# Sample attention: key pages turned by VectorE in 32x32 blocks, dots on sixteen 32x32 tiles, and eight gate pieces and half a projection unit moved into the stage

## The edit

Key groups are no longer transposed by TensorE. VectorE transposes each group in place, as a 128 x 2048 operand, in blocks of 32x32. The dots are then made for two groups together by 64 matmuls, each with 32 rows (`part`), 32 columns (`hp`) and 256 columns of keys, so that sixteen 32x32 tiles of the array are addressed; the sum over a head's 64 dimensions and over both heads of a pair runs over `b`. The queries are laid out for this in `q_blk` (sixteen small DMAs issued by ScalarE and eight VectorE copies). ScalarE and VectorE no longer copy turned keys; ScalarE copies all turned probabilities. The key ring has 4 slots and is released by the dots, by twos; the value ring has 4 slots. Of the gate pieces 16 to 31, those from 24 on move from prompt attention into sample attention, where VectorE evicts and scales them; GpSimd no longer scales the last four gate units, and scales three quarters after they come back. The recurrence half of projection unit 0 is computed between the last value groups. In the parts of the diff on GpSimd's order, VectorE's order and TensorE's order only the new side is given, as the old one stands above.

```diff
-        K_RING, V_HERE, V_MORE, KPT = 3, 3, 4, 8
+        K_RING, V_HERE, V_MORE = 4, 2, 2
         V_RING = V_HERE + V_MORE
-        GATES_AT = (6, 0, 2, 4)
-        KP_BANK = (4, 5)
+        GATES_AT = (0, 6, 2, 4)
         LEFT = 2
-        kpT_at = mix_at + 1024
-        kpT, e = sb("kpT", [P, KPT, 512], at=kpT_at)
-        k_page, v_at = sb("k_page", [P, K_RING, 4, HA * DH], at=e)
+        rows_late, k_at = sb("rows_late", [P, 4 * P], BF16, at=mix_at)
+        k_page, e = sb("k_page", [P, K_RING, 4, HA * DH], at=k_at)
+        q_blk, v_at = sb("q_blk", [P, 4, 4, 2, 2, 2, 32], at=e)
         v_here, e = sb("v_here", [P, V_HERE, 4, HA * DH], at=v_at)
-        v_more, f = sb("v_more", [P, V_MORE, 4, HA * DH], at=n_at)
-        assert f <= raw_at
-        g_ring, _ = sb("g_ring", [P, 2, 2 * T], at=v_at)
-        g_last, _ = sb("g_last", [P, 2 * T], at=a_end)
+        v_more, f = sb("v_more", [P, V_MORE, 4, HA * DH], at=x_at)
+        k_new, f = sb("k_new", [P, 4, NS], at=f)
+        assert f <= free_at
...
-        IN_HEADS = 16
-        UNITS_IN_HEADS = IN_HEADS // 4
+        IN_HEADS, IN_PROMPT = 16, 24
...
+        def piece_bank(i):
+
+            return head_bank(i) if i < IN_HEADS else 6 if i == IN_HEADS else 7 if i < IN_PROMPT else 5
+
+        def key_slot(m):
+
+            return (m + 2) % K_RING
...
             def key_group(m):
-                pair, n = m // 8, m % 8
-                j = 4 * (2 * pair + n % 2) + n // 2
+                pair, i, e = m // 8, m % 8 // 2, m % 2
+                j = 4 * (2 * pair + i % 2) + 2 * (i // 2) + e
                 if m >= K_RING:
-                    pool.wait_ge(S("kp_turned"), 4 * (m - K_RING + 1))
-                pool.indirect_dma_start(out=k_page[:, m % K_RING, :, :].rearrange("p s d -> p (s d)"), out_offset=None,
+                    pool.wait_ge(S("kp_used"), (m - K_RING) // 2 + 1)
+                pool.indirect_dma_start(out=k_page[:, key_slot(m), :, :].rearrange("p s d -> p (s d)"), out_offset=None,
                                         in_=w["cache_k"].rearrange("a (r s) h d -> (a r) (s h d)", s=4),
                                         in_offset=bass.IndirectOffsetOnAxis(ap=kv_row[:, j:j + 1], axis=0)
-                                        ).then_inc(S(f"k_in{m % K_RING}"), 16)
+                                        ).then_inc(S(f"k_in{key_slot(m)}"), 16)
 
...
+                key_group(0)
+                key_group(1)
+                value_group(0)
+                value_group(1)
+                pool.memset(q_blk[:, :, :, :, :, :, :], 0.0).then_inc(S("q_zero"), 1)
+                for m in range(4):
+                    pool.wait_ge(S("pp_done"), LOWS_AFTER + m // 2)
+                    low_part(m)
+                pool.wait_ge(S("pv_done"), STEPS)
+                key_group(2)
+                key_group(3)
+                pool.wait_ge(S("q_blk_done"), 1)
+                pool.wait_ge(S("k_new_done"), 1)
+                value_group(2)
+                lows(at_unit["gate", 7])
+                key_group(4)
+                key_group(5)
+                value_group(3)
+                for m in range(6, 12):
                     key_group(m)
                 for pair in range(1, 4):
+                    for i in range(4):
+                        for m in range(8 * pair + 2 * i + K_RING, min(8 * pair + 2 * i + K_RING + 2, 32)):
+                            key_group(m)
+                        for m in range(8 * pair - 8 + 2 * i + V_RING, 8 * pair - 8 + 2 * i + V_RING + 2):
+                            value_group(m)
+                        if pair == 2 and i == 1:
+                            lows(at_unit["proj", 0])
+                        if pair == 3 and i == 1:
                             lows(at_unit["proj", 1])
+                for m in range(24 + V_RING, 32):
...
-                    if m:
-                        gate_out(IN_HEADS + m)
+                    if m % 2 and m < STEPS - 1:
+                        gate_out(IN_HEADS + m // 2 + 1)
...
+                    if m == 9:
+                        act.wait_ge(S("biased"), 1)
+                        for a in range(4):
+                            for b in range(4):
+                                act.dma_start(q_rep[32 * a:32 * a + 32, :, b, :],
+                                              qT[32 * b:32 * b + 32, :, 0:NS]).then_inc(S("q_rep_in"), 16)
...
+            def block_queries():
+                dve.wait_ge(S("q_zero"), 1)
+                dve.wait_ge(S("q_rep_in"), 16 * 16)
                 for hh in range(2):
                     for par in range(2):
                         at = par * 16 + hh * NQ
+                        for dh in range(2):
+                            ins = dve.tensor_copy(q_blk[:, :, :, par, hh, dh, at:at + NQ],
+                                                  q_rep[:, :, 2 * hh + dh, :].rearrange("p c (b two q) -> p two b c q", two=2, q=NQ)
+                                                  [:, par])
                 ins.then_inc(S("q_blk_done"), 1)
...
+                def keys(m):
+
+                    page = k_page[:, key_slot(m), :, :].rearrange("p s d -> p (s d)")
+                    dve.wait_ge(S(f"k_in{key_slot(m)}"), 16 * (m // K_RING + 1))
+                    dve.transpose(page, page).then_inc(S("kp_turned"), 1)
+
+                def maxima(pair):
+                    dve.wait_ge(S("kp_used"), 4 * pair + 4)
                     if pair:
                         dve.wait_ge(S("att_exp"), STEPS + pair)
-                    link(dve.tensor_reduce(stat[:, at:at + 1], flat[:, 512 * first:512 * (first + banks)], AX_X, ALU.max))
-
...
+                def gate_out(i):
+
+                    if i % 4 == 3:
+                        dve.wait_ge(S("unit_done"), at_unit["gate", i // 4] + 1)
+                    else:
+                        dve.wait_ge(S("half_done"), 3 * (i // 4) + i % 4 + 1)
+                    dve.wait_ge(S(f"head_stored{i % 3}"), 16 * (i // 3))
+                    dve.tensor_tensor(g_piece(i), ps[:, piece_bank(i), 0:HT], rms[:, i % 2 * HT:i % 2 * HT + HT],
+                                      ALU.mult).then_inc(S("gate_out"), 1)
...
+                for m in range(8):
+                    keys(m)
+                    if m % 2:
+                        o_scale(m // 2)
+                    if m in (3, 5, 7):
+                        gate_out(IN_PROMPT + m // 2 - 1)
                 for pair in range(1, 4):
                     maxima(pair - 1)
+                    keys(8 * pair)
                     if pair >= 2:
                         rows_out(pair - 2)
+                    gate_out(IN_PROMPT + 2 * pair + 1)
+                    keys(8 * pair + 1)
                     inverse(pair - 1)
+                    for m in range(8 * pair + 2, 8 * pair + 8):
+                        keys(m)
+                        if m == 8 * pair + 3 and pair >= 2:
+                            heads_out(pair - 2)
+                        if m == 8 * pair + 5 and pair < 3:
+                            gate_out(IN_PROMPT + 2 * pair + 2)
...
-                    if IN_HEADS + 1 + m < PIECES:
-                        gate_piece(IN_HEADS + 1 + m, (0, 1))
+                    if m % 2 == 0 and m < STEPS - 2:
+                        gate_piece(IN_HEADS + 1 + m // 2, (0, 1))
...
-                def turn(m):
-
-                    if m % 4 == 0:
-                        pe.wait_ge(S(f"k_in{m // 4 % K_RING}"), 16 * (m // 4 // K_RING + 1))
-                    if m >= 2:
-                        pe.wait_ge(S("kpT_odd" if m % 2 else "kpT_even"), m // 2)
-                    for j in range(4):
-                        ins = pe.transpose(ps[:, KP_BANK[m % 2], j * P:(j + 1) * P],
-                                           k_page[:, m // 4 % K_RING, j, P * (m % 4):P * (m % 4) + P], ident)
-                    ins.then_inc(S("kp_turned"), 1)
-
-                def dots(pair, n):
-                    kc, par, g = n // 2, n % 2, 8 * pair + n
-                    if n == 0 and pair:
+
+                def biases(pair):
+
+                    if pair:
                         pe.wait_ge(S("att_exp"), STEPS + pair)
                         pe.wait_ge(S("sp_exp1"), pair)
-                    if par == 0:
-                        mine = slice(NS * (kc // 2), NS * (kc // 2) + NS)
-                        pe.matmul(ps[:, kc, :], rows_b[mine, pair * P:(pair + 1) * P],
-                                  bias_s[mine, 512 * (kc % 2):512 * (kc % 2) + 512],
-                                  start=True, stop=False, skip_group_check=True)
-                    pe.wait_ge(S("kpT_even"), 2 * g + 2)
-                    pe.wait_ge(S("kpT_odd"), 2 * g + 2)
-                    for hp in range(4):
-                        ins = pe.matmul(ps[32 * hp:32 * hp + 32, kc, :], q_blk[:, pair, hp, par, :],
-                                        kpT[:, (4 * g + hp) % KPT, :], start=False, stop=par == 1, skip_group_check=True)
```

(123 more changed lines are left out.)

179 lines of the change are left out of this document (57 added, 122 removed).

## The computation

```python
def sample_attention(layer, cache_k, cache_v, cache_idx_k, page_table, q, k, v, iq, ik, iw, pos):
    ...
    return indexed_sparse_attention(q, iq, iw, pos, ik_all, kv_gather)

def mixer_block(...):
    (q, k, v, iq, ik, iw, hq, hf, hi, hg, ga, gb) = jnp.split(h @ w_in, IN_OFFSETS, axis=-1)
    ...
    merged = jax.nn.sigmoid(ga) * (attn @ w_proj_attn) + jax.nn.sigmoid(gb) * (o.reshape(B, T, WIDTH_B) @ w_proj_hgrn)
    return merged @ w_out, k, v, ik, s_new
```

## Baseline

| what | value |
|---|---|
| measured time, median of 3 | 1610.72 us |
| profiled execution, its span | 1608.0 us |
| PE busy | 1546.5 us (96%) |
| PEld busy | 1427.7 us (89%) |
| DVE busy | 1108.3 us (69%) |
| ACT busy | 641.7 us (40%) |
| POOL busy | 634.8 us (39%) |
| DMA, mean over the span | 127 GB/s |
| first key transpose on PE | 919.4 us |
| last matmul on value pages begins | 1090.4 us |

### Profiler output for the unedited kernel

How to read it: one execution, slowest core, us unless ns; L and a number is a source line. 1 busy time by engine, 2 the same in 40 slices (tenths; PEclk the granted TensorE clock), 3 DMA queues, 4 the chain that set the end, 5 groups by cost and what they waited for, 6 DMA issues and landing times. The chain is left out here.

```text
span 1608.0 us, 30555 instructions
## 1 busy us (share of the span) xinstructions
PE 1546.5 (96%) x12306; PEld 1427.7 (89%) x12309; DVE 1108.3 (69%) x1685; ACT 641.7 (40%) x1173; POOL 634.8 (39%) x495
## 2 busy tenths in 40 slices
PE   9899999999999999999999889998998999999998
PEld 7899999999967999988887656668998999999998
DVE  7998877783316789896957443446578988778742
ACT  5455444443354234332244433322244544444431
POOL 4253444446521345512133423345433444444441
PEclk9999999999989999998999999999999999999999
DMA  7133332233611232224243488996222233323322
GB/s 194 54 85 99 93 109 83 83 103 108 206 53 42 68 108 80 79 71 120 77 132 130 159 333 342 420 368 248 87 79 60 73 99 105 93 75 91 109 78 70
DMA packets 195755, 203.67 MB, mean 127 GB/s; under 512 B 6928, under 2 KB 182096, under 8 KB 187168
## 3 DMA queue, kind: packets, MB, share of 16 engines
q1 hardware_dynamic: 175712, 107.91, 23.6%
q0 software_dynamic: 12256, 77.93, 12.6%
q10 hardware_dynamic: 7648, 15.89, 2.6%
HBM read 187.21 MB, written 14.30 MB: 125 GB/s over the span
## 5 line engine op out<-in xcount | busy, mean ns | idle before, releaser
L2296 PE MATMUL ps<-b_lo,w_hi 128*128 128x288 f32 x1064 | 313.7, 295 | 6.4 <-ACT snap L964 3.1
L2298 PE MATMUL ps<-b_hi,w_hi 128*128 128x288 f32 x1064 | 315.5, 296 | 0.0
L711 POOL TENSOR_TENSOR w_lo<-raw,w_hi 128x512 fp32r<-128x512 f32 x114 | 173.8, 1532 | 240.9 <-DVE sum_f L1477 124.6
L696 POOL TENSOR_TENSOR w_lo<-raw,w_hi 128x512 fp32r<-128x512 f32 (+1 forms) x122 | 168.5, 1413 | 248.0 <-ACT w_hi L897 247.9
L897 ACT ACTIVATE w_hi<-raw 128x512 fp32r<-128x512 f32 (+4 forms) x265 | 201.8, 765 | 106.4 <-PE ps L2171 82.1
L2171 PE MATMUL ps<-hid_hi,w_hi 128*128 128x288 f32 x704 | 209.6, 298 | 0.0
L2169 PE MATMUL ps<-hid_lo,w_hi 128*128 128x288 f32 x704 | 208.4, 296 | 0.0
L2170 PE MATMUL ps<-hid_hi,w_lo 128*128 128x288 f32 x704 | 208.1, 296 | 0.0
L2296 PEld LDWEIGHTS ps<-b_lo,w_hi 128*128 128x128 f32 x1064 | 199.8, 188 | 8.3 <-ACT w_hi L897 3.7
L2298 PEld LDWEIGHTS ps<-b_hi,w_hi 128*128 128x128 f32 x1064 | 200.1, 188 | 0.0
L703 POOL TENSOR_TENSOR w_lo<-raw,w_hi 128x512 fp32r<-128x512 f32 x112 | 133.7, 1204 | 155.9 <-ACT w_hi L897 155.0
(11 more groups left out here) (364 smaller groups left out, 3675.4 us busy)
## 6 DMA issues: line engine op xcount, KB each, us to landing
raw<-in_ffn_w_gate SPq DMA_DIRECT2D x44, 512.0 KB, 4.0
raw<-in_ffn_w_up SPq DMA_DIRECT2D x44, 512.0 KB, 5.3
raw<-in_w_in SPq DMA_DIRECT2D x22, 1024.0 KB, 5.3
raw<-in_ffn_w_down SPq DMA_DIRECT2D x48, 384.0 KB, 3.4
gates<-scratch_g ACTq DMA_DIRECT2D x4, 1152.0 KB, 10.0
raw<-in_ffn_w_down SPq DMA_DIRECT2D x16, 256.0 KB, 3.0
raw<-in_w_out SPq DMA_DIRECT2D x4, 1024.0 KB, 5.3
scratch_x<-xT ACTq DMA_DIRECT2D x1, 2304.0 KB, 11.7
```

The source lines that it names most:

```text
L696: ins = pool.tensor_tensor(raw_unit(u, w_lo)[:, part], raw_unit(u, raw)[:, part], hi_unit(u)[:, part].bitcast(F32), ALU.subtract)
L711: pool.tensor_tensor(raw_part(u, m, w_lo), raw_part(u, m, raw), in_four(hi_block(u, b)).bitcast(F32), ALU.subtract).then_inc(S("w_lo_done" ...
L2296: pe.matmul(dst, hi[:, i * P:(i + 1) * P], x_lo, start=begin, stop=False, skip_group_check=True)
L2298: ins = pe.matmul(dst, hi[:, i * P:(i + 1) * P], x_hi, start=False, stop=end, skip_group_check=True)
```

## Measured

The kernel now needs 2.0% more time.

The kernel became slower: 1644.07 us (median of 4 runs, 1638.54 to 1648.78) against 1612.52 us before (4 runs); the ratio is 1.0196, 95% interval 1.0167 to 1.0226. The profiled execution of after has a span of 1645.9 us, 37.9 us above that of before.

A forecast was written before the change was run, and what follows sets the result against it. DMA was to bound sample attention: prompt attention 17 us shorter, then from 902 us 150 us for 60 groups plus 28 us gaps and tail, ending at 1080 instead of 1098; 17 us won, 1594 us, range 1575 to 1615.

The forecast's parts named there:

- the last step of the sum: End of sample attention with the recurrence half: 1080 us where before it was at 1098, counted as 17 us won.
- TensorE then has room in the stage, and the DMA sets it: Sample attention: 71.9 us of key transposes leave TensorE, so page fetches at the full rate, 2.5 us a group, bound it.
- 17 to 67 us for the dots: Sample attention: guess for 1024 small matmuls replacing 33.7 us of dots, by whether sixteen or four tiles run together.
- 178 (902 to 1080): Sample attention from 902 us: about 60 groups, 150 us at full rate, plus 28 us for gaps and tail.
- The price of VectorE's transposes: Sample attention: 32 transposes on VectorE put at 73 us, against 44 us of copies that fall away.
- My strongest way to a slower kernel: Sample attention: transposes take twice 2.29 us, each pair a serial loop of fetch, transpose and dots; 1622 us; slower given 0.17.
- Prompt attention loses 25 us of work ... 17 us: Prompt attention: eight gate pieces, 25 us, leave; less filler and query DMAs holding ScalarE cut the gain to 17 us.
- The recurrence half moved in, 6.3 us off the projections: Recurrence half of a projection unit, 6.3 us, moves into sample attention from behind, hidden in its gaps and tail.
- The gate pieces in the stage: Eight pieces of 3.1 us, 25 us, move from prompt attention into sample attention, where TensorE was to have room.
- the shorter rings: Sample attention: rings of 4 and 4 slots, for 3 and 7, cost gaps; gaps and tail together counted 28 us.

## Afterwards

### Why the prediction was wrong

The forecast was 1594 us, 17 us won; measured were 1644.07 against 1612.52 us, ratio 1.0196. The 17 us were all to come from a shorter prompt attention; the stage behind it was to last as long as before (the last step of the sum, 1098 less 1080, gives 18 and not 17). In the two profiled executions, 37.9 us apart, the miss is 54.9 us: 24.7 in the stage of sample attention, 14.6 in prompt attention, 10.1 in the projections, 5.5 ahead of all three.

**The main cause: TensorE ran out of instructions.** The change replaces 71.9 us of transposes and 33.7 us of dots, few and wide, by 1024 small fp32 matmuls; with their weight loads and the pieces that moved in, sample attention ran 7142 TensorE instructions instead of 4073. They come by DMA in blocks of 256 (16.4 KB), beside the key and value pages that the stage fetches. In the later pairs blocks stood about 6 us apart, and TensorE was idle 31.6 us for nothing but the next instruction (0.7 us before); 30.9 us of that lie between the softmax of the first pair and that of the last (pairs 1 to 3), a stretch that became 19.0 us longer. With half as many dot instructions over the same columns and all pages, these waits fell to 2.3 us, that stretch became 12.2 us shorter and the kernel took 1627.05 us. With all instructions and a quarter of the columns the dots' busy time fell by 25.6 us and the kernel stayed at 1644.41 us. With most value pages not fetched the waits fell to 17.9 us and the kernel took 1611.08 us, part of that from other waits. The lower clock of the stage (0.90, 1.00 before) isn't the main cause: with half the instructions it was 0.88, and the kernel was 17 us faster all the same.

The Trainium skill, "Runtime: NRT & Kernel Launch", section "Instruction fetch mechanics", says that instructions come in blocks of 16 KiB, 256 of them, and that the cost of crossing a block's edge is mostly hidden. The block's size agrees with the 28 packets of 0.46 MB; hidden it isn't here, where the edges cost 31.6 us.

**"TensorE then has room in the stage, and the DMA sets it": the step that failed.** TensorE had room in busy time: 29.28 of 40 us from 1000 to 1040 us, 38.01 before. But the waits for instructions took that room, and the DMA engines moved 352 GB/s there, not 419. I counted TensorE's work in microseconds, 17 to 67 us for the dots, and 54.7 us came out; I never counted the instructions. The stage with the recurrence half took 203.9 us, where I had it at 178 (902 to 1080) and where before it took 179.2. With half as many dot instructions pairs 1 to 3 came close to the state that I had forecast: the DMA engines were busy 0.97 of the time there, at 394 GB/s.

**The price of VectorE's transposes: right.** 73 us forecast, 72.9 us measured, 2.30 us each. My strongest way to a slower kernel let them cost twice that and put the kernel at 1622 us, some 11 us above before, where 31.6 were measured. That cost didn't occur; only its other half, fetch, transposes and dots in series, was seen: freeing VectorE's queue of waits for TensorE shortened pair 0 from 43.8 to 37.3 us. But with that order the kernel took 1642.95 us, no clear gain, since pairs 1 to 3 then waited more for instructions.

**"Prompt attention loses 25 us of work ... 17 us": mis-sized.** It became 2.4 us shorter. Half of the gate pieces had gone, and with them what filled TensorE's waits: those for the scaled probabilities and for the turned ones rose from 6.8 us to 22.2 us. Before, then after (us in all, times, longest):

```profile
PE ps L2679 <- ACT probT_p L1257: 3.6, 2, 2.5
PE ps L2669 <- DVE prob_p L1937: 3.2, 3, 1.9
...
PE ps L2670 <- DVE prob_p L1926: 11.4, 8, 2.2
PE ps L2680 <- ACT probT_p L1248: 10.8, 9, 2.5
```

The granted clock, averaged over the stage, fell from 0.98 to 0.86. A gate matmul at a granted clock of 0.50, the lower of the two levels (1.2 and 2.4 GHz), is 0.24 us from the next, against 0.131 us at full clock. In the kernel after, start us and duration us, nine matmuls apart:

```profile
944.06 0.44 PE L2172 MATMUL ps<-n_hi,w_hi 128*128 128x288 f32 x1
...
946.22 0.44 PE L2172 MATMUL ps<-n_hi,w_hi 128*128 128x288 f32 x1
```

The sixteen query DMAs, which held ScalarE for 8.9 us, were the smaller part: issued by GpSimd instead, they left prompt attention at 93.1 us, 2.4 us less, where the runs that kept them on ScalarE lay at 94.7 to 95.9 us. That the chain and the clock hold the rest is read from the waits and wasn't tried by itself.

**The recurrence half moved in, 6.3 us off the projections: given back and more.** The projections behind it should have gone from 49.7 us, which already leave that half out, to no more than that; they took 59.8 us. GpSimd now scales three gate quarters (19.8 us) ahead of the low parts of a weight unit, and TensorE waited 8.1 us for these. With these low parts made before the last two quarters, and the query DMAs moved, the kernel took 1634.23 us and the projections 52.2 us.

**The gate pieces in the stage: no net cost that the runs resolve.** With 144 of their 192 matmuls left out the kernel took 1642.08 us, 2 us less and within the spread. They weren't free everywhere: without these matmuls pairs 1 to 3 were 9.2 us shorter, with 23.8 us of waits for instructions; the first pair was 4.3 us longer, at a granted clock of 0.64 for 0.81. Whether the clock alone gave that back wasn't tried.

**What stays open.** In front of prompt attention, in code that the change leaves alone, 5.5 us went with a lower clock (0.77, 1.00 before) for which no cause was found. With half the instructions pairs 1 to 3 were still 6.8 us longer than before; there TensorE waited for keys not yet turned, and VectorE 38.2 us for key pages, with the DMA engines nearly full. What the shorter rings have to do with that wasn't tried.

### What to carry to other kernels

Count instructions, not only microseconds, when work is cut into small tiles in a stage that also keeps the DMA engines full: here 256 instructions of TensorE cost some 6 us, however little work they held, while pages came at some 300 to 420 GB/s. Idle time that the profile puts down to "issue", at a fixed distance in instructions and inside groups that wait for nothing, is the sign of it. And work moved out of a stage shortens it only if it wasn't filler in a chain: 25 us less gave 2.4 us.

### What the runs showed of the hardware

The distance at which instruction blocks came went with the DMA traffic. In the kernel after, the packets of 256 TensorE instructions began 3.4 and 3.5 us apart where the DMA engines moved 175 and 158 GB/s, and no less than 5.8 us apart elsewhere in the later pairs. With most value pages not fetched, nine of 22 distances were 3.4 to 4.1 us. At the four stops from 1081 to 1100 us TensorE went on 2.35 to 2.51 us after such a packet began.

The small matmuls themselves cost both by column and by instruction. A step of dots that no wait broke took, at full clock, 2.76 us with 128 recorded 32x32 matmuls of 256 fp32 columns (21.6 ns for each with its weight load), 2.35 us with half as many of 512 columns, and 1.48 us with 128 of 64 columns. So between the edges of blocks the columns are the larger part: three quarters of them less saved 1.28 us of a step, half of the instructions less 0.41 us. With half the instructions a step took 4.08 us at a granted clock of 0.50, the lower level, and 2.35 us at the higher one.
